# Three places where a weight split changes its turn on VectorE, in a hybrid decoder step

### What is the reference?

```python
def _layer(h, ...):
    h = h + 0.5 * _swiglu(_rms(h, p['g_ffn1']), p['w_ffn1_gate'], p['w_ffn1_up'], p['w_ffn1_down'])
    mix, ckv, krope, hT_re, hT_im = _mixer(_rms(h, p['g_mix']), ...)
    h = h + mix
    h = h + 0.5 * _swiglu(_rms(h, p['g_ffn2']), p['w_ffn2_gate'], p['w_ffn2_up'], p['w_ffn2_down'])

def _mixer(u, ...):
    ...
    y_a = (z * jax.nn.sigmoid(z @ p['w_glu'] + p['b_glu'])) @ p['w_a_out']
    ...
    # prompt: causal attention over 512 keys; sample: over 4096 cached keys and the new ones
    o = jnp.einsum('blhc,chd->blhd', o_lat, p['w_uv']).reshape(bsz, L, MLA_HEADS * V_DIM)
    y_b = o @ p['w_b_out']
    merged = jax.nn.sigmoid(g_a) * y_a + jax.nn.sigmoid(g_b) * y_b
    return merged @ p['w_out'], ckv, krope, hT_re, hT_im
```

### What was edited?

Only VectorE's program is changed, and only in its order. The split of the weight slot (next_lo, which calls split_lo) moves ahead of another piece of work at three places:

- at the end of step 31, the split of that step's jobs comes before inverse_sum (a reciprocal, and diag, with which TensorE scales and transposes the last block of probabilities) and before the negated maxima in s5p;
- after job J_POST + 3, it comes before the reciprocal, the product and sel of the combination;
- after job J_POST + 7, the job's evacuation and its split come before the low part of the sample tokens' o.

```diff
@@ -1581,7 +1581,6 @@
-        last = slice(UPB, None, UPB + 1)
         for n in range(4 * H):
@@ -1604,9 +1603,6 @@
                 attended(hd - 1)
-            if n == 4 * H - 1:
-                inverse_sum(n)
-                nc.vector.tensor_scalar(s5p[:, NR, 0:8], stat[:, 0, last], -1.0, None, ALU.mult).then_inc(S.comb_dve, 1)
             for k in now:
                 next_lo(k)
@@ -1615,11 +1611,14 @@
             if 24 <= n < 28:
                 glu_low(n - 24)
+        inverse_sum(4 * H - 1)
 
         def job_whole(k):
             job_out(k)
             next_lo(k)
 
+        last = slice(UPB, None, UPB + 1)
+        nc.vector.tensor_scalar(s5p[:, NR, 0:8], stat[:, 0, last], -1.0, None, ALU.mult).then_inc(S.comb_dve, 1)
         job_whole(J_POST)
@@ -1632,14 +1631,13 @@
-        job_out(J_POST + 3)
+        job_whole(J_POST + 3)
         dve.wait_ge(S.comb_pe, 3)
         link(nc.vector.reciprocal(s5p[:, TA, 8:16], e[:, 2, 0:8]))
         link(nc.vector.tensor_tensor(s5p[:, NR, 8:16], s5p[:, TA, 8:16], s5p[:, TA, 0:8], ALU.mult))
         dve.wait_ge(S.g_ready, UC)
         nc.vector.tensor_tensor(sel[:, :, :], groupsum[:, 0:HT].rearrange("p (o n) -> p o n", o=1).to_broadcast([P, DEC_BATCH, HT]),
                                 s5p[:, NR, 8:16].rearrange("p (b o) -> p b o", o=1).to_broadcast([P, DEC_BATCH, HT]), ALU.mult).then_inc(S.comb_dve, 1)
-        next_lo(J_POST + 3)
         job_whole(J_POST + 4)
@@ -1652,9 +1650,9 @@
         nc.vector.tensor_copy(o_t[:, :, SEQ:TOK], e[:, 1, 0:UC * NEW].rearrange("p (c n) -> p c n", c=UC)).then_inc(S.comb_dve, 1)
+        job_whole(J_POST + 7)
         dve.wait_ge(S.oh_done, 2)
         nc.vector.tensor_tensor(o_lo[:, :, SEQ:TOK], o_t[:, :, SEQ:TOK], o_hi[:, :, SEQ:TOK].bitcast(FP), ALU.subtract).then_inc(S.o_ready, 1)
-        job_whole(J_POST + 7)
```

### Where does the old version spend its time?

One profiled execution on the slowest core, in us unless ns is written; L12 is line 12 of the kernel. 1 busy time (PEld: TensorE's weight loads), 2 busy tenths in 40 slices (PEclk: granted clock), 3 DMA queues, 4 the chain that ended last, 5 costly groups with the idle time before them and its releaser, 6 DMA issues.

```text
span 1375.5 us, 28561 instructions
## 1 busy us (share of the span) xinstructions
PE 1339.9 (97%) x11784; PEld 1245.7 (91%) x11784; DVE 615.5 (45%) x1021; ACT 418.0 (30%) x694; POOL 337.9 (25%) x350
## 2 busy tenths in 40 slices
PE   7999999999999999989999999999999999999997
PEld 7999998999999998867777666999999999999997
DVE  6335336234337895534344444465423323333344
ACT  5232221222234221422322333444322222222234
POOL 0219237127313110622222220022120021021022
PEclk9999999999999999999999999999999999999998
DMA  6223212322315212569999988432222322222321
GB/s 238 84 70 107 88 58 78 99 76 77 100 45 186 86 63 72 172 217 313 333 314 328 319 306 297 152 125 92 77 76 92 93 79 88 95 82 82 99 72 65
DMA packets 78931, 189.14 MB, mean 138 GB/s; under 512 B 10225, under 2 KB 13202, under 8 KB 78514
## 3 DMA queue, kind: packets, MB, share of 16 engines
q1 hardware_dynamic: 73762, 176.90, 38.7%
q10 hardware_dynamic: 3024, 6.69, 1.3%
q0 software_dynamic: 2048, 4.20, 1.0%
HBM read 178.06 MB, written 9.69 MB: 136 GB/s over the span
## 4 chain that ended last, share of the span: by engine, by line
PE 86%; DVE 6%; POOL 3%; ACT 2%; issue 1%; DMA 1%; ACTq 0%; DVEq 0%; POOLq 0%
PE d L1704 60%; PE e L1995 8%; PE e L2048 2%; PE e L2029 2%; DVE w_lo L1111 2%; PE d L2079 2%; PE d L2058 1%; PE d L2069 1%; PE e L2032 1%; PE e L2041 1%; ACT w_hi L599 1%; PE e L1724 1%; PE d L1724 1%; PE e L1872 1%; DMA h<-x 1%
## 5 line engine op out<-in xcount | busy, mean ns | idle before, releaser
L1111 DVE TENSOR_TENSOR w_lo<-raw,w_hi 128x1024 fp32r<-128x1024 f32 (+2 forms) x191 | 223.5, 1170 | 386.6 <-ACT w_hi L599 385.9
L1704 PE MATMUL d<-x_hi,w_hi 128*128 128x272 f32 x1616 | 337.9, 290 | 8.6 <-DVE w_lo L1321 6.8
L1704 PE MATMUL d<-x_hi,w_lo 128*128 128x272 f32 x1616 | 335.7, 289 | 0.0
L1704 PE MATMUL d<-x_lo,w_hi 128*128 128x272 f32 x1616 | 334.4, 289 | 0.0
L599 ACT CAST w_hi<-raw 128x1024 fp32r<-128x1024 f32 (+2 forms) x191 | 185.8, 973 | 469.7 <-PE d L1704 449.7
L1704 PEld LDWEIGHTS d<-x_hi,w_hi 128*128 128x128 f32 x1616 | 255.8, 189 | 11.1 <-DVE w_lo L1321 6.8
L1704 PEld LDWEIGHTS d<-x_lo,w_hi 128*128 128x128 f32 x1616 | 255.2, 189 | 0.0
L1704 PEld LDWEIGHTS d<-x_hi,w_lo 128*128 128x128 f32 x1616 | 253.5, 190 | 0.0
L962 POOL TENSOR_TENSOR hid<-silu,up 128x544 f32<-128x544 f32 x42 | 56.9, 1355 | 498.9 <-DVE up L1184 487.0
L1704 PE MATMUL d<-hid_hi,w_hi 128*128 128x272 f32 x640 | 134.4, 291 | 4.8 <-DVE w_lo L1111 2.7
L1704 PE MATMUL d<-hid_hi,w_lo 128*128 128x272 f32 x640 | 132.4, 288 | 0.0
(11 more groups left out here) (358 smaller groups left out, 1849.8 us busy)
## 6 DMA issues: line engine op xcount, KB each, us to landing
kv<-kv_src SPq DMA_DIRECT2D x256, 256.0 KB, 4.1
raw<-w_gu SPq DMA_DIRECT2D x87, 512.0 KB, 3.4
raw<-w_post SPq DMA_DIRECT2D x34, 512.0 KB, 4.1
raw<-w_d1b SPq DMA_DIRECT2D x16, 384.0 KB, 3.2
raw<-w_d2b SPq DMA_DIRECT2D x16, 384.0 KB, 3.2
raw<-w_in SPq DMA_DIRECT2D x10, 512.0 KB, 3.4
gates<-gate_m ACTq DMA_DIRECT2D x12, 272.0 KB, 3.7
raw<-w_d1a SPq DMA_DIRECT2D x8, 384.0 KB, 3.0
```

The costliest lines, as they stand in the source:

```text
L1111: nc.vector.tensor_tensor(w_lo[:, s % 2, 0:n, :], raw[:, raw_pos(s), 0:n, :], w_hi[:, s % 2, 0:n, :].bitcast(FP), ALU.subtract).then_inc(S ...
L1704: ins = mm(out[:, b, :], w[:, pos, c0 + k, :], x[:, k, b * HALF:(b + 1) * HALF], start=first, stop=stop)
```

### How long did it take before?

| | before |
|---|---|
| time, median of 3 executions | 1378.21 us (1377.48 to 1382.9) |
| the profiled execution | 1377.48 us |
| its span | 1375.5 us |
| TensorE busy | 1339.9 us (97%) |
| VectorE busy | 615.5 us (45%) |
| ScalarE busy | 418.0 us (30%) |
| chain that ended last, TensorE's share | 86% |
| chain that ended last, VectorE's share | 6% |

### Did it help?

Slower: a run takes 0.79% more time than it did.

| | before | after |
|---|---|---|
| time, median | 1378.21 us (1377.48 to 1382.9) | 1388.81 us (1386.63 to 1393.55) |
| ratio to before | | 1.0079, 95% interval 1.0062 to 1.0095 |
| span of the profiled execution | 1375.5 us | 1388.7 us |
| TensorE busy | 1339.9 us | 1347.3 us |
| VectorE busy | 615.5 us | 616.4 us |

The kernel became 0.8% slower, 10.9 us by the ratio. VectorE's work is the same; TensorE, with the same matmuls, is busy 7.4 us longer.

What follows compares the result with a forecast made beforehand. The prediction took TensorE, almost without a gap between prompt attention and second feed-forward block, as the bound. Waits of 1.5 + 1.5 + 2.65 = 5.65 us turned 1378.2 into about 1383.9 us, range 1381.0 to 1386.8 us.

Steps and rivals of the forecast that it cites:

- Which waits arise: At three places in VectorE's order, a 1.23 us w_lo subtraction comes ahead of a short instruction TensorE needs at once.
- Their sizes: TensorE waits about 1.5 us for diag, 1.5 us for sel and 2.65 us for the sample part of o_lo.
- the waits are in series and nothing gives them back: TensorE work follows each of the three waits, so they sum to 5.65 us; a time near 1378 us is unlikely.
- What follows a wait: Behind the waits, shifting both engines alike leaves the later distances as they are, with TensorE at a granted clock of 1.00.
- The way past the bound: Every wait also empties TensorE's queue; restarting the weight loads adds about 0.5 us each, ending near 1385.5 us.

### Why the prediction missed its range

The change made the kernel 10.9 us slower (0.79%, interval 0.62% to 0.95%) for two causes: three waits of TensorE on VectorE, which with the slower starts behind them cost 6.4 us, and a cut of TensorE's granted clock behind two of the waits, which stretched the same matmuls by another 4.6 us (both by traces). The prediction had 5.65 us slower, 1383.9 us with a range to 1386.8 us; measured were 1388.8 us.

- **Which waits arise.** It said that at three places a 1.23 us subtraction for w_lo comes ahead of a short instruction that TensorE needs at once. Right: all three waits stand in the trace. With one place changed at a time the kernel took 1.0 us (first; by its interval the time alone may be no change), 4.3 us (second) and 4.6 us (third) more, together 9.9 us.
- **Their sizes.** It said 1.5, 1.5 and 2.65 us. TensorE idled for 1.35, 1.51 and 2.81 us, 5.67 us in all. Right, with a slip in the first: from its own rows, 868.12 to about 869.5, it is 1.4 us.
- **That the waits are in series and nothing gives them back.** Right: behind the region the kernel after stays 13.2 us behind the kernel before (in the two recorded executions, 2.12 us of it from before the region) to the end, also over the norm ahead of the second feed-forward block.
- **What follows a wait.** This step failed. It held that shifting both engines alike leaves the later distances as they are, and so priced the later matmuls as in the kernel before, at a granted clock of 1.00. In the kernel after they did not keep that clock. After TensorE had idled for 1.51 us for sel, the vector of the second place, the granted clock fell from 1.00 to 0.50 within the next 4.5 us, and sel's matmuls and the next two jobs took 9.95 us in place of 6.58. After the third wait of 2.81 us the first tiles of the next branch took 10.79 us in place of 9.01. The Trainium skill, in "TensorE: Matmul & The Clock Gate", under "What's actually happening", says that the throttled state is the default and activity releases it, with two levels, 1.2 and 2.4 GHz; the trace agrees on the levels, with 0.50 and 1.00 in the stretches that hold one, and the clock came back while TensorE worked (1.00 again from 893.3 us).
- **The way past the bound.** As the strongest reason for a longer time it named the restart of TensorE's weight loads, 0.5 us for each wait and 1385.5 us. No run shows 0.5 us. The first matmuls behind each wait did take longer at a clock of 1.00, but by 0.26 or 0.27 us (transposes 1.16 us in place of 0.89), 0.8 us in all, where this way had 1.5; whether the weight loads are the reason was not tested. The larger part is the clock: with 33 superfluous matmuls in the second and third wait, so that TensorE hardly idled there and the delays stayed, the granted clock stayed at 1.00, the jobs took their old 1.58 and 1.51 us, and the kernel lost 0.46% (0.29% to 0.62%) and not 0.79%. That is the waits' part alone: 0.46% of the 1380.62 us that the kernel before took in the executions beside it is 6.4 us, and the traces give 6.44.

Many executions show the same: the mean granted clock was 0.9904 in 35 executions of the kernel before and 0.9871 in 27 of the kernel after, 0.9889 and 0.9890 with the second or the third place changed alone, and 0.9903 with the two waits filled.

What stays open: with only the first place changed, the recorded execution shows a cut to 0.51 behind sel's thin matmuls (32 columns each), more than ten microseconds after the wait and with TensorE busy in between. The mean clock over 12 executions of that kernel was 0.9902 against 0.9904 before, so this wait costs the clock little on the whole; how often those matmuls alone are followed by a cut was not measured. Why the first wait, of 1.35 us, was not followed by a cut in the kernel after and the second, of 1.51 us, was, stays open too.

### What carries over to other kernels?

Where TensorE is the bound, price a new wait twice: what it delays, and what the following matmuls cost if the clock is cut to half; here that raised the loss from 6.4 to 10.9 us. On the engine that feeds it, the short instruction that a matmul waits for goes ahead of the long one that is needed only later. If a wait can't be avoided, look for matmuls that are due anyway to put into it: here even useless ones brought the loss from 0.79% to 0.46%, while due ones were not tried.

### What did the runs show of the hardware that was not expected?

A wait of 1.51 us of a TensorE that was otherwise busy was followed by a stretch at 0.50 of the clock (887.8 to 890.7 us, and most of the time to 893.3), and the fall came only after the matmuls had begun again: 1.00 was still granted from 883.3 to 885.0 us. With the third place changed alone, the fall came within its wait of 2.81 us (0.89 on average from 889.1 to 891.9 us, 0.50 behind it). Executions of one and the same kernel differ with their mean granted clock: the kernel before took 1376.05 us at 0.993 and 1383.05 us at 0.987. The cuts differ outside the region too: from 560 to 600 us, where the programs are the same, the recorded execution of the kernel before had 0.95 and that with the waits filled 0.83. So the trace of one execution tells what a cut costs, and only many executions tell how often it comes.
